# Convolution FFNs from their fifth step on: prepared activations and matmuls of 512 columns

**Profile.** How to read it: one execution, slowest core, us unless ns; L and a number is a source line. 1 busy time by engine, 2 the same in 40 slices (tenths; PEclk the granted TensorE clock), 3 DMA queues, 4 the chain that set the end, 5 groups by cost and what they waited for, 6 DMA issues and landing times.

```text
span 1763.1 us, 34784 instructions
## 1 busy us (share of the span) xinstructions
PE 1752.9 (99%) x13798; PEld 1687.8 (96%) x13798; DVE 1276.5 (72%) x1859; ACT 1025.4 (58%) x1536; POOL 98.0 (6%) x144
## 2 busy tenths in 40 slices
PE   9999999999999999999999999999999999999998
PEld 8999999999999999999999999999999999998887
DVE  7667867877787886787876687788666776556665
ACT  5776555666555567655567755566444655446444
POOL 4000000122000013000000000002000020000000
PEclk9999999999999999999999999999999999999999
DMA  9445654534565545565554456556555553545652
GB/s 305 149 144 166 195 189 156 189 124 142 169 213 179 181 161 161 168 215 178 166 189 146 146 172 205 179 175 210 174 189 192 161 173 129 171 121 193 197 182 96
DMA packets 238486, 306.32 MB, mean 174 GB/s; under 512 B 13762, under 2 KB 212980, under 8 KB 238332
## 3 DMA queue, kind: packets, MB, share of 16 engines
q1 hardware_dynamic: 236708, 300.27, 53.0%
q0 software_dynamic: 1552, 4.28, 0.7%
q10 hardware_dynamic: 104, 0.07, 0.0%
HBM read 303.53 MB, written 1.07 MB: 173 GB/s over the span
## 4 chain that ended last, share of the span: by engine, by line
PE 98%; DVE 1%; ACT 1%; DMA 1%; issue 0%; DVEq 0%; POOL 0%; POOLq 0%; ACTq 0%
PE ps L1089 27%; PE ps L1090 27%; PE ps L1091 27%; PE ps L1445 7%; PE ps L1447 3%; PE ps L1256 1%; DMA sb_raw<-in_da_w_qkv 1%; PE ps L1276 1%; PE ps L1601 0%; PE ps L1306 0%; PE ps L1248 0%; PE ps L1293 0%; PE ps L1102 0%; PE ps L1373 0%; PE ps L1331 0%
## 5 line engine op out<-in xcount | busy, mean ns | idle before, releaser
L1659 DVE TENSOR_TENSOR sb_w_lo<-sb_raw,sb_w_hi 128x2048 fp32r<-128x2048 f32 x283 | 646.3, 2290 | 277.3 <-ACT sb_w_hi L890 276.7
L1089 PE MATMUL ps<-sb_a_hl,sb_w_hi 128*128 128x256 f32 x2608 | 746.7, 286 | 1.8 <-DVE sb_a_hl L1673 1.0
L1090 PE MATMUL ps<-sb_a_hl,sb_w_hi 128*128 128x256 f32 x2608 | 737.7, 283 | 0.0
L1091 PE MATMUL ps<-sb_a_hl,sb_w_lo 128*128 128x256 f32 x2608 | 737.6, 283 | 0.0
L890 ACT ACTIVATE sb_w_hi<-sb_raw 128x2048 fp32r<-128x2048 f32 x283 | 538.3, 1907 | 184.6 <-PE ps L1091 118.6
L1089 PEld LDWEIGHTS ps<-sb_a_hl,sb_w_hi 128*128 128x128 f32 x2608 | 499.6, 192 | 10.0 <-issue 6.2
L1090 PEld LDWEIGHTS ps<-sb_a_hl,sb_w_hi 128*128 128x128 f32 x2608 | 499.8, 192 | 0.4
L1091 PEld LDWEIGHTS ps<-sb_a_hl,sb_w_lo 128*128 128x128 f32 x2608 | 499.7, 192 | 0.0
L1089 PE MATMUL ps<-sb_hh,sb_w_hi 128*128 128x256 f32 x912 | 257.0, 282 | 0.0
L1090 PE MATMUL ps<-sb_hl,sb_w_hi 128*128 128x256 f32 x912 | 256.8, 282 | 0.0
L1091 PE MATMUL ps<-sb_hh,sb_w_lo 128*128 128x256 f32 x912 | 256.6, 281 | 0.0
(11 more groups left out here) (261 smaller groups left out, 1815.7 us busy)
## 6 DMA issues: line engine op xcount, KB each, us to landing
sb_raw<-in_ffn_w_up SPq DMA_DIRECT2D x102, 1024.0 KB, 5.4
sb_raw<-in_ffn_w_down SPq DMA_DIRECT2D x66, 1024.0 KB, 4.9
sb_raw<-in_da_w_qkv SPq DMA_DIRECT2D x23, 1024.0 KB, 5.3
sb_raw<-in_ffn_w_gate SPq DMA_DIRECT2D x22, 1024.0 KB, 5.3
sb_raw<-in_w_o SPq DMA_DIRECT2D x16, 1024.0 KB, 4.9
sb_raw<-in_sb_w_qkv SPq DMA_DIRECT2D x12, 1024.0 KB, 5.2
sb_raw<-in_xa_wkv SPq DMA_DIRECT2D x8, 1024.0 KB, 5.7
sb_raw<-in_w_in SPq DMA_DIRECT2D x8, 1024.0 KB, 5.7
```

The source lines that it names most:

```text
L1089: pe.matmul(o, hi1, hi2, start=start, stop=False, skip_group_check=True)
L1090: pe.matmul(o, hi1, lo2, start=False, stop=False, skip_group_check=True)
L1091: return pe.matmul(o, lo1, hi2, start=False, stop=stop, skip_group_check=True)
L1659: dve.tensor_tensor(w_lo[:, a % RING, :], raw[:, a % RING, :], w_hi[:, a % RING, :].bitcast(F32), ALU.subtract).then_inc(lo_ready, 1)
```

**Starting point.**

| | us |
|---|---|
| median of 3 runs (lowest, highest) | 1764.82 (1764.22, 1764.9) |
| the profiled execution | 1764.83 |
| its span | 1763.1 |
| TensorE busy | 1752.9 (99%) |
| VectorE busy | 1276.5 (72%) |
| ScalarE busy | 1025.4 (58%) |
| weight loads' DMA queue, share of the 16 engines | 53.0% |

**Reference program.**

```python
D_MODEL, SEQ, D_FF, CONV_W = 1024, 256, 2752, 3

def rmsnorm(x, g):
    return x * lax.rsqrt(jnp.mean(x * x, axis=-1, keepdims=True) + EPS) * g

def conv_gated_ffn(h, w_up, conv_w, conv_b, w_down):      # w_up: 1024 x 5504, w_down: 2752 x 1024
    u = h @ w_up
    u = causal_depthwise_conv(u, conv_w) + conv_b         # three taps over time, per channel
    gate, val = jnp.split(u, 2, axis=-1)
    return (jax.nn.silu(gate) * val) @ w_down

for layer in range(4):
    x = x + mixer(rmsnorm(x, attn_norm[layer])) @ w_o[layer]
    x = x + conv_gated_ffn(rmsnorm(x, ffn_norm[layer]), ...)
```

**Change tried.** Conv FFNs use the wide form in steps 4 to 9 (`NORM_FROM = 4`). For these steps the activations get the root multiplied in beforehand: VectorE writes x times gain times root to `kT` (`normal_x`, half of the channels in step 1, half in step 2), ScalarE copies it to `a_hi[1]` (`normal_hi`), and VectorE subtracts to give `a_lo[1]` (`normal_lo`, at down 0). TensorE waits for both halves once, ahead of its loop. `take` of such a step is then `copy_low` on ScalarE and one addition on VectorE, with no multiply. ScalarE's, VectorE's and SyncE's loops get TensorE's form: steps 2 and 3 written out, then three turns of two steps, in the gated FFNs too. In the packed step `hl` comes ahead of VectorE's last split, and ScalarE's last split between the two silus. TensorE's waits for U banks are adapted. The gated FFNs' products are the same.

```diff
@@ -31,8 +31,8 @@
 DEPTH = 4
 F1, F2 = 2752, 2816
 NSTEP = 11
-NLOOP, LSTEPS = 2, 4
-PE_NLOOP, PE_LSTEPS = 3, 2
+NLOOP, LSTEPS = 3, 2
+NORM_FROM = 4
 NCH = 2 * NSTEP
 HD = 64
 N_BUCKETS, MAX_DIST = 32, 128
@@ -70,9 +70,14 @@
     return 0.8 - 0.6 * math.exp(-0.3 * layer)
 
 
+def first_wide(ph):
+
+    return 2 if ph["gated"] else NORM_FROM
+
+
 def plan():
 
...
@@ -450,7 +460,11 @@
 
         def wide(ph, s0):
 
-            return ph["wide"] and 2 <= s0 < NSTEP - 1
+            return first_wide(ph) <= s0 < NSTEP - 1
+
+        def normal(ph, s0):
+
+            return wide(ph, s0) and not ph["gated"]
 
         def wide_parts(ph, c, e):
 
...
@@ -470,10 +484,13 @@
 
             up(0, 0)
             up(1, 0)
+            for d in range(2):
+                up(d + 2, 0)
+                down(d, 0)
             with eng.Fori(0, NLOOP) as i:
                 for d in range(LSTEPS):
-                    up(d + 2, LSTEPS * i)
-                    down(d, LSTEPS * i)
+                    up(d + 4, LSTEPS * i)
+                    down(d + 2, LSTEPS * i)
             up(NSTEP - 1, 0)
             for s in range(NSTEP - 3, NSTEP):
                 down(s, 0)
...
@@ -999,12 +1016,20 @@
                         for i in range(4):
                             prep_pair(ph["then"], i)
                 elif kind == "ffn":
+                    def normal_hi(half, ph=ph):
+
+                        cs = slice(4 * half, 4 * half + 4)
+                        act.wait_ge(norm_ready, 2 * ph["index"] + half + 1)
+                        act.activation(a_hi[1][:, cs, :], kT[:, cs, :], ACT.Copy).then_inc(norm_hi, 1)
+
                     def up(s0, s, ph=ph):
                         b = up_block(ph, s0, 0)
                         if s0 == 0 and ph["dst"] != "tok":
                             split(b + 2)
                         if not packed(ph, s0):
                             split(b + 3, s)
+                        if s0 in (1, 2) and not ph["gated"]:
+                            normal_hi(s0 - 1)
                         if s0 == 0:
                             root(ph["stat"])
                         def newest_tap(c):
@@ -1013,10 +1038,7 @@
                                 return
                             u = ph["u"] + 2 * s0 + c
                             f = ph["f"] + 2 * s0 + c
-                            if wide(ph, s0):
-                                act.wait_ge(us_ready, ph["us"] + 2 * (s0 - 2) + c + 1 + 2 * s)
-                            else:
-                                act.wait_ge(u_free, u + 1 + 2 * s)
+                            act.wait_ge(u_free, u + 1 + 2 * s)
                             if f >= 2:
                                 act.wait_ge(hid_ready, f - 1 + 2 * s)
                             ps = rows(ph, s0, c)
@@ -1044,6 +1066,8 @@
                         copy_low(1)
                         newest_tap(1)
                         for c in range(2):
+                            if packed(ph, s0) and c:
+                                split(b + 4)
                             f, ps = ph["f"] + 2 * s0 + c, rows(ph, s0, c)
                             if ph["conv"] is not None:
                                 act.wait_ge(conv_t0, 2 * f + 1 + 4 * s)
@@ -1056,8 +1080,6 @@
                                 act.wait_ge(hid_ready, f - 1 + 2 * s)
                                 src = us[ps, c, 0, :]
                             act.activation(sil[ps, c, :], src, ACT.Silu).then_inc(sil_ready, 1)
-                        if packed(ph, s0):
-                            split(b + 4)
                         for c in range(2):
                             if c == 0 and s0 >= 2:
 
@@ -1441,10 +1463,10 @@
                     u, wl, cs = ph["u"] + 2 * s0 + c, weights(up_block(ph, s0, part), KC), slice(c * P, (c + 1) * P)
 
                     if wide(ph, s0):
-                        o = PS[:, wide_bank(ph, part, c), :]
-                        pe.matmul(o.rearrange("p (e t) -> p e t", e=2), wl[0][:, k, cs], a_hl[a][:, :, k, :], start=k == 0,
+                        o, of = PS[:, wide_bank(ph, part, c), :], 1 if normal(ph, s0) else a
+                        pe.matmul(o.rearrange("p (e t) -> p e t", e=2), wl[0][:, k, cs], a_hl[of][:, :, k, :], start=k == 0,
                                   stop=False, skip_group_check=True)
-                        return pe.matmul(o[:, T:2 * T], wl[1][:, k, cs], a_hi[a][:, k, :], start=False, stop=k == KC - 1,
+                        return pe.matmul(o[:, T:2 * T], wl[1][:, k, cs], a_hi[of][:, k, :], start=False, stop=k == KC - 1,
                                          skip_group_check=True)
                     return product(UB[u % 4][:, part * T:(part + 1) * T], wl[0][:, k, cs], wl[1][:, k, cs],
                                    a_hi[a][:, k, :], a_lo[a][:, k, :], k == 0 and part == 0, k == KC - 1)
@@ -1478,7 +1500,7 @@
                             u = ph["u"] + 2 * s0 + c
                             if wide(ph, s0) and s0 == 2 and k == 0:
                                 pe.wait_ge(u_free, u - 3 + max(part, c) + part * c)
-                            elif wide(ph, s0 - 1) and part == 0 and k == 0:
+                            elif (wide(ph, s0) or wide(ph, s0 - 1)) and part == 0 and k == 0:
                                 pe.wait_ge(u_free, u - 1 + 2 * s)
                             elif part == 0 and k == 0 and u >= 4:
                                 pe.wait_ge(u_free, u - 3 + 2 * s)
@@ -1498,7 +1520,7 @@
                     for part in range(2):
                         b, u = up_block(ph, s0, part), ph["u"] + 2 * s0 + part
                         wait_block(pe, b)
-                        pe.wait_ge(u_free, u - (1 if ph["wide"] else 3))
+                        pe.wait_ge(u_free, u - 1)
                         wh, wl = weights(b, KC)
                         for h in range(2 - part):
                             cs = slice(h * P, (h + 1) * P)
@@ -1563,10 +1585,12 @@
                 first_down = False
                 up(3, 0)
                 down(1, 0)
-                with pe.Fori(0, PE_NLOOP) as i:
-                    for d in range(PE_LSTEPS):
-                        up(d + 4, PE_LSTEPS * i)
-                        down(d + 2, PE_LSTEPS * i)
+                if not ph["gated"]:
+                    pe.wait_ge(norm_lo, 2 * ph["index"] + 2)
+                with pe.Fori(0, NLOOP) as i:
+                    for d in range(LSTEPS):
+                        up(d + 4, LSTEPS * i)
+                        down(d + 2, LSTEPS * i)
                 if packed(ph, NSTEP - 1):
                     packed_up(NSTEP - 1)
                 else:
@@ -2017,8 +2041,25 @@
                     chunk_pairs(ph, finish, ph["n"] + N + 5)
 
             def ffn(ph):
+                def normal_x(half):
+
+                    for c in range(4 * half, 4 * half + 4):
+                        ins = dve.scalar_tensor_tensor(out=kT[:, c, :], in0=x[:, c, :],
+                                                       scalar=gains[:, c, G_FFN + ph["conv"]:G_FFN + ph["conv"] + 1],
+                                                       in1=r_all[:, 0, :], op0=ALU.mult, op1=ALU.mult)
+                    ins.then_inc(norm_ready, 1)
+
+                def normal_lo(half):
+
+                    cs = slice(4 * half, 4 * half + 4)
+                    dve.wait_ge(norm_hi, 2 * ph["index"] + half + 1)
+                    dve.tensor_tensor(a_lo[1][:, cs, :], kT[:, cs, :], a_hi[1][:, cs, :].bitcast(F32), ALU.subtract)\
+                        .then_inc(norm_lo, 1)
+
                 def up(s0, s):
                     b = up_block(ph, s0, 0)
+                    if s0 in (1, 2) and not ph["gated"]:
+                        normal_x(s0 - 1)
                     if s0 == 0 and ph["dst"] != "tok":
                         split(b + 2)
                     late_root = s0 == 1 and ph["dst"] == "tok"
@@ -2046,9 +2087,11 @@
                             ins.then_inc(u_free, 1)
                             return
                         if wide(ph, s0):
-                            dve.wait_ge(low_copied, ph["us"] + 2 * (s0 - 2) + c + 1 + 2 * s)
+                            dve.wait_ge(low_copied, ph["low"] + 2 * (s0 - first_wide(ph)) + c + 1 + 2 * s)
                             dve.tensor_tensor(us[:, c, :, :], wide_parts(ph, c, 0), u_low[:, c, :, :], ALU.add)\
                                 .then_inc(u_free, 1)
+                            if normal(ph, s0):
+                                return
                             dve.wait_ge(u_free, u + 1 + 2 * s)
                             dve.tensor_tensor(us[:, c, :, :], us[:, c, :, :], both(r_all[:, 0, :]), ALU.mult)\
                                 .then_inc(us_ready, 1)
@@ -2095,8 +2138,8 @@
                             dve.memset(hid[0:HD, c, :], 0.0)
                         dve.tensor_tensor(hid[ps, c, :], sil[ps, c, :], val, ALU.mult).then_inc(hid_ready, 1)
                     if packed(ph, s0):
```

(18 more changed lines are left out.)

**Effect.** The edit hardly moved the run time (-0.42%).

The changed kernel takes 1757.08 us (median of 6 runs, 1756.81 to 1757.67), the kernel before 1764.78 (6 runs, 1764.04 to 1765.23): a ratio of 0.9958, 95% interval 0.9948 to 0.9969. The profiled execution took 1757.14 us with a span of 1755.4; the one before had 1763.1.

A forecast was written before the change was run, and what follows sets the result against it. The prediction took TensorE, busy 99% of the span, to bound the kernel. From 1764.83 us it took 9.8 us for faster wide `up`s and added 2.0 us for the conv FFNs' ends: 1757.0 us, range 1754.5 to 1763.0.

The forecast's parts named there:

- What bounds the kernel: Whole kernel: TensorE, busy 99% of the span; time is won only there, or lost where a feeding engine comes late.
- 24 x 0.41 = -9.8: Conv FFN steps 4 to 9: each of 24 wide `up`s falls from 11.51 to 11.10 us; other bound -4.6 us.
- Rival A: Wide conv `up`s: all run at the slower 512-column pace, gaining 0.2 us each; 1761.8 us, chance 0.16.
- The take and its copy: Wide conv steps: ScalarE copies, VectorE adds; second take 4.29 us behind the first, no wait of TensorE.
- The loop of the feeders, 16.34 us: VectorE and ScalarE in wide steps: loop grows from 15.33 us, still 0.46 us inside TensorE's 16.80 us step.
- rival C: Wide steps: feeders' loop exceeds 16.80 us, excess gathers over six steps; at 17.5 us, 1774 us; chance 0.08.
- Preparation, new wait, loop borders at 0: Conv FFNs: preparing activations fits in feeders' idle time; TensorE's new wait and the moved loop borders cost 0.
- The ends, +2.0: Each conv FFN's end: VectorE 1.2 us later, costing 0.5 us at the next stage's first product, four times.
- Rival B: FFN ends: lag passes in full or preparation delays a split; 1.5 us per FFN, 1761.0 us, chance 0.12.
- Rival D: Wide `up`s: never below 11.40 us, the fastest 256-column pace, gaining 0.11 us each; 1764.2 us, chance 0.04.

The follow-up runs named there:

- experiment 1: The changed kernel without its wide steps in the conv FFNs (first wide step set to 10), all else kept: 1764.15 us.
- experiment 10: The changed kernel with TensorE's loop over the FFN steps written out, the other engines as they are: 1757.44 us.
- experiment 11: The changed kernel with all engines' FFN loops written out and wide products from step 6 instead of 4: 1760.89 us.
- 32 pieces: The changed kernel with ScalarE's second low copy of each wide conv step cut into 32 pieces of 16 columns: 1791.56 us.
- experiment 3: The changed kernel with VectorE's split for the next stage, at each FFN's end, moved behind all four pair subtractions: 1755.79 us.
- experiment 4: Experiment 3's kernel with VectorE's memset of the packed step's unused half moved ahead of that step's first taps: 1755.45 us.
- experiment 6: The changed kernel with wide products in conv FFN steps 4 to 8 only, step 9 narrow and written out: 1756.62 us.
- experiment 2: The changed kernel with the packed step's splits on VectorE and ScalarE back in their old places: 1760.37 us.

**Why the prediction came out right, and which terms were off.**

- **What bounds the kernel:** right. Without wide products the time is the kernel before's (experiment 1), and what the trace shows of the change is TensorE's pace or its wait for a feeder.
- **24 x 0.41 = -9.8:** mis-sized. Twenty `up`s have 0.41. The first of each FFN has 11.51 - 11.29 = 0.22, and its `down` takes 0.06 back: -8.8. By whole stretches, with the hundredths that these roundings leave out, it is 4 x 2.27 = -9.1. I had read the 11.32 as belonging to an unrolled step; experiments 10 and 11 show that in a conv FFN it is the first wide step behind a narrow one, looped or not. Rival A, the slow pace everywhere, did not come.
- **The take and its copy:** right, 4.34 us for 4.29, and TensorE waits for no bank.
- **The loop of the feeders, 16.34 us:** right in kind, the experiments give 16.2. The 16.51 us in the changed kernel is one interval between takes that don't yet come at TensorE's pace; what held the second of them was not separated. With 32 pieces the loop passes TensorE's 16.8, and rival C's sum, 6 x (18.04 - 16.80) + 0.5 = 7.9 us per FFN, is near the 8.6 measured. That it comes so near is in part luck, since the 8.6 hold some 2 us of the lower clock, which the sum doesn't have.
- **Preparation, new wait, loop borders at 0:** right, by experiment 1.
- **The ends, +2.0:** the mechanism was right, with `hh` 1.21 us later for a forecast of 1.2, and so was the place in three FFNs, with +0.50 in each. The fourth has 0.23, and not at the next stage's first product but at the sum of squares: +1.7 in all. Experiments 3, 4 and 6 show the cause: less work of VectorE ahead of the first product takes away the handover's part, this and the earlier memset take away all of it, and so does a last step without the longer chain. Rival B's step, the lag passing through in full, needs the old order (experiment 2): with it the stretch is 18.39 us, 1.3 more than the 17.09 without lag, about the 1.2 us of lateness.
- Rival D's floor of 11.40 us does not hold, in 24 of 24 wide steps.

- **The fourth layer's mixer, at 0:** it was 0.22 us longer, which no term of the sum has and no run explains.

The sum as measured is -9.08 + 1.73 + 0.22 = -7.1, for a forecast of -7.8: the steps gave 0.8 less than forecast, and the ends took 0.3 less. The 0.1 us between forecast and median is partly luck, for 0.6 us of the measured 7.7 lie in the start-up, which the change doesn't touch.

The Trainium skill ("TensorE: Matmul & The Clock Gate", Back-to-back issue gap) has N/2.4 + 2.5 ns for the gap behind an isolated matmul. The estimate from it, 0.08 us gained by a wide `up`, is too low: the trace has 0.41 and 0.22 in this stream of weight loads and products. The same section says that in such a stream the spacing is set by both instructions. The trace is in keeping with that: the columns streamed are equal, 768 a tile, and one weight load and one matmul in three fell away. Which of the two saves the time was not separated.

**What to carry to other kernels.**

A price taken from a steady step is that of a steady step: look separately at the first step behind a change of form. When a cheaper step lets the bounding engine arrive sooner, put the gain beside the slack of the last step: here one step's lag, not the sum of six, decided what was lost, and the order of a few instructions on VectorE and ScalarE was worth 1.3 us (experiment 3) and 3.3 us (experiment 2). To find a loop's true length below the pace that hides it, lengthen it in doses until it shows.

**What the runs showed of the hardware.**

- **Two paces of the same instructions.** A wide `up` takes 11.10 or 11.29 us with no gap: the 512-column matmul is 0.230 or 0.236 us ahead of the next on average, from the first tile to the last. In the conv FFNs the slow one goes with a slow `down` (5.76) and stands behind a narrow step, wherever that is. The gated FFNs show that this is not all: there the slow pace stands in two steps running (1212.14 and 1229.14, with `down`s of 5.71 and 5.76), and in the last FFN in every other step from its third wide one on, with `down`s that are alike (5.57). What picks the pace stays open. It is not code running for the first time: with TensorE's steps written out (experiment 10), steps 5 to 9 have 11.10.
- **Short ScalarE instructions in a row are cheap.** A copy of 128x512 from PSUM takes 0.59 us; as 4, 8 and 32 pieces 0.74, 0.99 and 2.46 us, so 0.05 to 0.06 us for each further one, though the row of one piece of 16 columns is 0.32 us long. The Trainium skill ("Perfetto Trace Analysis", Optimizing Scalar/DVE Operations) has about 51 ns of overhead for each ScalarE instruction on PSUM, with the other half of its latency overlapping the next instruction; the runs agree with the 51 ns.
- **The clock.** In the kernel with 32 pieces TensorE stood for 3.44 us (298.0 to 301.42), and the granted clock was 0.50, the 1.2 GHz level, in 301.42:305.00. It is back at 1.00, the 2.4 GHz level, in 309:313. Up to 306.70 the matmuls of 256 columns start 0.21 us apart, behind that 0.12 again. The 144 matmuls took 19.55 us without another long wait, for 17.09 at full clock: 2.5 us. The stretches of the other kernels, with waits of 0.2 to 0.9 us, show 1.00.
